# Attention values with stationary value heads, and first expert weights by halves of the columns

## The diff under test

In the values of the attention, a head's values (128 keys by 64) are now the stationary operand and the turned probabilities (128 keys by 128 tokens) the moving one. The two heads of a pair write to partitions 0 to 63 and 64 to 127 of one bank, so that the result comes out turned over. The reciprocals of the denominators are spread over 64 columns for each unit (`spread`), turned over by TensorE in bank 5 (`turn_recip`), copied by ScalarE (`copy_recip`) and multiplied in (`normalise`), once for four pairs; the high and low parts of the result are made there too (`att_high`, `att_low`). The transposes and copies between the attention and the projection are gone. The output weights are loaded with rows in the order of the new layout, by three transfers, and GpSimd waits for another semaphore ahead of the bias tables of group b.

A chunk of w1 is now 256 rows by 1024 columns, in place of 128 rows by 2048: the gate half of all rows goes first (banks 0 and 1), then the linear half (banks 2 and 3). The sigmoid and its product with the gate are made while the second half runs.

```diff
         nslope = at("nslope", [P, 2 * NP + 2], F32, r1 + 90016)
         gain_rows = at("gain_rows", [4, P], F32, r1 + 89504)
-        att_lo = at("att_lo", [P, ND, SEQ], F32R, r1 + 40960)
+        inverse = at("inverse", [P, SEQ], F32, r1 + 151552)
+        lo_places = (r1 + 124928, r1 + 126976, r1 + 149504, *(r1 + 36864 + 2048 * c for c in range(5)))
+        att_lo = [at(f"att_lo{c}", [P, SEQ], F32R, lo_places[c]) for c in range(ND)]
         wout_hi_last = at("wout_hi_last", [P, 2, 2048], F32R, r1 + 90 * KB + 40960)
         norm_out = at("norm_out", [P, 2, 512], F32, r1 + 32768)
         bias_raw = at("bias_raw", [P, 2, 512], F32, r1 + 57344)
...
             def load_w1(i, e, k):
 
-                e = e if isinstance(e, int) else bass.ds(e, 1)
-                src = w1[0, e, k * P:(k + 1) * P, :]
-                src = src if len(src.shape) == 2 else src.rearrange("e p n -> (e p) n")
-                sp.dma_start(ring[slot(i, k)][:, :], src).then_inc(w_in_ring[slot(i, k)], 16)
+                e = slice(e, e + 1) if isinstance(e, int) else bass.ds(e, 1)
+                rows, cols = slice(k % 4 * 2 * P, (k % 4 + 1) * 2 * P), slice(k // 4 * FF, (k // 4 + 1) * FF)
+                src = w1[0, e, rows, cols].rearrange("e (j p) n -> p (e j) n", p=P)
+                sp.dma_start(ring[slot(i, k)][:, :].rearrange("p (j n) -> p j n", j=2), src
+                             ).then_inc(w_in_ring[slot(i, k)], 16)
 
             def load_w2(e, k, c):
...
                 sp.wait_ge(chunk_used, number(i, c) - CH + 1)
 
             wait_half_used(sp, 9)
-            sp.dma_start(wout_sb, w_out[0].rearrange("(k p) n -> p k n", p=P)).then_inc(wout_in, 16)
-            sp.wait_ge(att_turned, 2 * NT)
+            for hh in range(2):
+                sp.dma_start(wout_sb[hh * HD:(hh + 1) * HD, 0:4, :],
+                             w_out[0, hh * 4 * HD:(hh + 1) * 4 * HD].rearrange("(k d) n -> d k n", d=HD)
+                             ).then_inc(wout_in, 16)
+            sp.dma_start(wout_sb[:, 4:8, :], w_out[0, AQ * HD:].rearrange("(k p) n -> p k n", p=P)).then_inc(wout_in, 16)
+            sp.wait_ge(att_lo_done, ND)
...
             head_factors(3)
-            pool.wait_ge(qkv_done, 20)
+            pool.wait_ge(qkt_turned, 13)
             for it in (2, 3):
...
 
+            def copy_recip(g):
+                act.wait_ge(recip_turned, g + 1)
+                act.activation(inverse[:, :], bank(5), ACT.Copy).then_inc(recip_copied, 1)
+
+            def att_high(g):
+
+                act.wait_ge(o_read, g + 3)
+                act.activation(xt_hi[:, g, :], att[g % 4][:, :], ACT.Copy).then_inc(att_hi_done, 1)
+
             def kind_of(n):
 
                 return "a" if n < 32 else "b", n // 16, n % 16
...
                     copy_unit(kind, it, u)
...
                     sink_exp(it, u // UN)
+                if n >= UN and u % UN == 3:
+                    copy_recip(n // UN - 1)
+                if n >= UN and u % UN == 6:
+                    att_high(n // UN - 1)
                 if kind == "b" and u % 2 == 1:
                     hi, loaded, _lo = wout_split(it, u // 8)
...
-                    act.wait_ge(wout_in, 16)
+                    act.wait_ge(wout_in, 48)
                     act.activation(hi[:, piece], loaded[:, piece], ACT.Copy).then_inc(wout_hi_done, 1)
 
-            for t in range(NT):
-                act.wait_ge(att_turned, 2 * t + 2)
-                act.activation(xt_hi[:, :, t * P:(t + 1) * P], bank(2 * t, 2).rearrange("p (k n) -> p k n", k=ND),
-                               ACT.Copy).then_inc(att_copied[0], 1)
-
+            copy_recip(NP - 1)
+            att_high(NP - 1)
             act.wait_ge(bias_in, 64)
             act.activation(bias_rows[:, :, :], bias_raw[:, :, :], ACT.Copy).then_inc(bias_split_hi, 1)
...
             def sigmoid(i):
 
-                act.wait_ge(chunk_used, used(i, W1C - 1))
+                act.wait_ge(chunk_used, used(i, W1C // 2 - 1))
                 if not (isinstance(i, int) and i == 0):
                     act.wait_ge(sig_ready, i)
                 act.activation(arg[:, :], bank(0, 2)[0:CAP, :], ACT.Relu, scale=-1.0, bias=limit[0:CAP, 0:1]
                                ).then_inc(arg_ready, 1)
                 act.wait_ge(arg_ready, i + 1)
                 if not (isinstance(i, int) and i == 0):
-                    act.wait_ge(prod_ready, i)
+                    act.wait_ge(act_ready, i)
                 act.activation(sig[:, :], arg[:, :], ACT.Sigmoid, scale=-ALPHA, bias=limit_arg[0:CAP, 0:1]
                                ).then_inc(sig_ready, 1)
...
                         act_high(i - 1)
                     hi_part(i, c + HI_LEAD)
-                    if c == 7 and first:
-                        x_high(i + 1)
+                    if c == 6:
                         sigmoid(i)
                     elif c == 7:
-                        sigmoid(i)
                         x_high(i + 1)
...
                 dve.reciprocal(recip[:, u8], den[:, u8]).then_inc(recip_ready, 1)
 
-            def normalise(kind, it, s, heads):
-                u8 = slice(8 * s, 8 * s + 8)
-                dve.wait_ge(recip_ready, it * 2 + s + 1)
-                dve.wait_ge(pv_done, it * 2 + s + 1)
-                for hh in heads:
-                    if kind == "a":
-                        col = it * 2 * HD + ((s + 4 * hh) * HD + ATT)
-                    else:
-                        col = (it - 2) * 4 * HD + ((2 * s + hh) * HD + ATT + AQ * HD)
-                    o = bank(6 + s).rearrange("p (i h d) -> p i h d", h=2, d=HD)[:, :, hh, :]
-                    r = recip[:, u8].rearrange("p (i h) -> p i h", h=2)[:, :, hh:hh + 1].to_broadcast([P, NT, HD])
-                    dve.tensor_tensor(qkv[:, :, bass.ds(col, HD)], o, r, ALU.mult).then_inc(o_read, 1)
+            def spread(g):
+
+                dve.wait_ge(recip_ready, g + 1)
+                dve.tensor_copy(att[g % 4][:, :].rearrange("p (u d) -> p u d", d=HD),
+                                recip[:, 8 * (g % 2):8 * (g % 2) + 8].unsqueeze(2).to_broadcast([P, 8, HD])
+                                ).then_inc(recip_spread, 1)
+
+            def normalise(g):
+
+                dve.wait_ge(pv_done, g + 1)
+                dve.wait_ge(recip_copied, g + 1)
+                dve.tensor_tensor(att[g % 4][:, :], bank(6 + g % 2), inverse[:, :], ALU.mult).then_inc(o_read, 1)
+
+            def att_low(g):
+                dve.wait_ge(att_hi_done, g + 1)
+                dve.tensor_tensor(att_lo[g][:, :], att[g % 4][:, :], xt_hi[:, g, :].bitcast(F32), ALU.subtract
+                                  ).then_inc(att_lo_done, 1)
...
...
-                before_it, before_s = (it, 0) if u >= 8 else (it - 1, 1)
-                if before_it >= 0:
-                    before_kind = "a" if before_it < 2 else "b"
+                g = n // UN - 1
+                if g >= 0:
                     if u % UN == 1:
-                        invert(before_kind, before_it, before_s)
-                    elif u % UN in (2, 4):
-                        normalise(before_kind, before_it, before_s, (u % UN // 2 - 1,))
+                        invert("a" if g < 4 else "b", g // 2, g % 2)
+                    elif u % UN == 2:
+                        spread(g)
+                    elif u % UN == 4:
+                        normalise(g)
+                    elif u % UN == 7:
+                        att_low(g)
             invert("b", 3, 1)
-            normalise("b", 3, 1, (0, 1))
-
-            for t in range(NT):
-                dve.wait_ge(att_copied[0], t + 1)
-                cols = slice(t * P, (t + 1) * P)
-                dve.tensor_tensor(att_lo[:, :, cols], bank(2 * t, 2).rearrange("p (k n) -> p k n", k=ND),
-                                  xt_hi[:, :, cols].bitcast(F32), ALU.subtract).then_inc(att_copied[1], 1)
+            spread(NP - 1)
+            normalise(NP - 1)
+            att_low(NP - 1)
...
                 dve.tensor_scalar(lin[:, :], bank(2, 2)[0:CAP, :], -LIMIT, 1.0, ALU.max, ALU.add).then_inc(lin_ready, 1)
 
+            def gate_part(i):
+
+                dve.wait_ge(sig_ready, i + 1)
+                dve.scalar_tensor_tensor(out=sig[:, :], in0=bank(0, 2)[0:CAP, :], scalar=LIMIT, in1=sig[:, :],
+                                         op0=ALU.min, op1=ALU.mult).then_inc(prod_ready, 1)
+
             def activate(i):
                 dve.wait_ge(lin_ready, i + 1)
-                dve.wait_ge(sig_ready, i + 1)
-                dve.scalar_tensor_tensor(out=lin[:, :], in0=lin[:, :], scalar=LIMIT + 1.0, in1=sig[:, :],
-                                         op0=ALU.min, op1=ALU.mult).then_inc(prod_ready, 1)
                 dve.wait_ge(prod_ready, i + 1)
                 if not (isinstance(i, int) and i == 0):
                     dve.wait_ge(act_turned, i)
-                dve.scalar_tensor_tensor(out=act_tok[:, :], in0=bank(0, 2)[0:CAP, :], scalar=LIMIT, in1=lin[:, :],
```

(96 more changed lines are left out.)

## The program it belongs to

```python
x = x + concatenate([out_a, out_b]) @ w_out          # x: 512 tokens x 1024, all float32
hf = rms_norm(x, ffn_norm_g)
x = x + moe_ffn(hf)                                  # top 4 of 32 experts
...
# both head groups: 8 heads each, 64 wide; a: keys within 128 tokens, with a sink; b: strided keys
s = where(valid, q @ k.T * 64 ** -0.5 + bias, -1e30)
m = max(s);  p = exp(s - m);  denom = sum(p)         # a: the sink joins in m and denom
o = (p @ v) / denom
...
# one expert, w1: 1024 x 2048, w2: 1024 x 1024
a = xg @ w1[e] + b1[e]
glu, lin = a[:, :1024], a[:, 1024:]
glu = minimum(glu, 7.0);  lin = clip(lin, -7.0, 7.0)
act = glu * sigmoid(1.702 * glu) * (lin + 1)
y = act @ w2[e] + b2[e]
```

## Baseline

| what | value |
|---|---|
| time, median of 3 runs | 1467.65 us (1466.63 to 1469.74) |
| the profiled execution: its time, its span | 1467.08 us, 1465.2 us |
| PE busy in the span | 1433.7 us (98%) |
| PE weight loads (PEld) | 1157.5 us (79%) |
| DVE busy | 1237.3 us (84%) |
| ACT busy | 1000.1 us (68%) |
| POOL busy | 319.9 us (22%) |
| HBM, mean over the span | 307 GB/s |

### Its profile

One profiled execution on the slowest core, in us unless ns is written; L12 is line 12 of the kernel. 1 busy time (PEld: TensorE's weight loads), 2 busy tenths in 40 slices (PEclk: granted clock), 3 DMA queues, 4 the chain that ended last, 5 costly groups with the idle time before them and its releaser, 6 DMA issues. The chain is left out here.

```text
span 1465.2 us, 20845 instructions
## 1 busy us (share of the span) xinstructions
PE 1433.7 (98%) x7108; PEld 1157.5 (79%) x7108; DVE 1237.3 (84%) x1244; ACT 1000.1 (68%) x851; POOL 319.9 (22%) x153
## 2 busy tenths in 40 slices
PE   8999999799999999999999999999999999999997
PEld 7887778676888888888888888888888888888885
DVE  6666654588999999999999999999999999999994
ACT  6435662345777777777777777777777777777773
POOL 2455261110211111111111122221111111111111
PEclk9999999889999999999999999999999999999999
DMA  7102005196999999999999999999999999999991
GB/s 277 59 0 116 1 1 201 55 360 262 397 383 379 373 376 381 378 378 381 379 373 377 372 374 383 379 377 378 371 375 375 375 376 377 377 379 379 378 350 34
DMA packets 89042, 450.34 MB, mean 307 GB/s; under 512 B 9025, under 2 KB 10065, under 8 KB 56241
## 3 DMA queue, kind: packets, MB, share of 16 engines
q1 hardware_dynamic: 81008, 421.84, 74.1%
q0 software_dynamic: 7392, 25.96, 7.7%
q10 hardware_dynamic: 608, 2.11, 0.4%
HBM read 433.09 MB, written 16.78 MB: 307 GB/s over the span
## 5 line engine op out<-in xcount | busy, mean ns | idle before, releaser
L1258 DVE TENSOR_TENSOR w_lo<-w,w_hi 128x2048 fp32r<-128x2048 f32 x384 | 858.1, 2279 | 0.1
L734 ACT ACTIVATE w_hi<-w 128x2048 fp32r<-128x2048 f32 x384 | 713.9, 1908 | 86.0 <-PE ps L1620 85.4
L1620 PE MATMUL ps<-w_hi,x_hi 128*128 128x512 f32 x1040 | 296.4, 407 | 3.1 <-DVE x_lo L1268 2.3
L1620 PE MATMUL ps<-w_lo,x_hi 128*128 128x512 f32 x1040 | 282.0, 393 | 0.0
L1620 PE MATMUL ps<-w_hi,x_lo 128*128 128x512 f32 x1040 | 280.6, 391 | 0.0
L538 POOL DMA_INDIRECT out<-y_tok,s_idx x32 | 176.0, 5501 | 452.3 <-POOLq L537 452.3
L1620 PEld LDWEIGHTS ps<-w_lo,x_hi 128*128 128x128 f32 x1040 | 197.1, 189 | 42.8
L1620 PEld LDWEIGHTS ps<-w_hi,x_lo 128*128 128x128 f32 x1040 | 196.1, 189 | 42.2
L1620 PEld LDWEIGHTS ps<-w_hi,x_hi 128*128 128x128 f32 x1040 | 186.8, 190 | 49.0 <-issue 13.1
L1620 PE MATMUL ps<-w_hi,act_hi 128*128 128x512 f32 x496 | 154.9, 393 | 1.5 <-issue 1.5
L1620 PE MATMUL ps<-w_hi,act_lo 128*128 128x512 f32 x496 | 154.5, 393 | 0.0
(11 more groups left out here) (258 smaller groups left out, 1416.0 us busy)
## 6 DMA issues: line engine op xcount, KB each, us to landing
w<-in_w SPq DMA_DIRECT2D x384, 1024.0 KB, 7.9
raw<-in_w_in SPq DMA_DIRECT2D x8, 1024.0 KB, 8.8
raw<-in_w_out SPq DMA_DIRECT2D x1, 4096.0 KB, 13.8
acc<-in_x SPq DMA_DIRECT2D x4, 512.0 KB, 4.9
hf_rows<-hf ACTq DMA_DIRECT2D x4, 512.0 KB, 2.8
out<-acc SPq DMA_DIRECT2D x4, 512.0 KB, 3.0
raw<-in_w_in SPq DMA_DIRECT2D x2, 512.0 KB, 7.9
x_tok<-hf_rows,g_idx POOLq DMA_INDIRECT x34, 8.5
```

The lines of the kernel that those rows point to most:

```text
L734: act.activation(w_hi[slot(i, c) % HR][:, :], ring[slot(i, c)][:, :], ACT.Copy).then_inc(hi_done, 1)
L1258: dve.tensor_tensor(w_lo_at[slot(i, c)][:, :], at_c[:, :], w_hi[slot(i, c) % HR][:, :].bitcast(F32), ALU.subtract).then_inc(lo_done, 1)
L1620: last = pe.matmul(bank(b), lhs[:, k, :], rhs[:, cols], start=(begin and j == 0 and m == 0), stop=(end and j == len(pieces) - 1 and m == 2))
```

## On the chip

Change in run time: -0.33%.

The changed kernel takes 1464.21 us (median of 6 runs, 1462.12 to 1465.31), the kernel before 1468.44 us beside it (1466.63 to 1470.06). The ratio is 0.9967, 95% interval 0.9957 to 0.9978: faster by 0.33%, some 4 us, where 21 were forecast.

The account below looks back on a forecast made before the run. TensorE was taken to set the pace in the attention loop and to be fully busy in the experts. Savings of 12 + 6 + 2.6, about 21 us, and nothing from the experts gave 1447 us, range 1437 to 1462.

Parts of the forecast that it names:

- The column halves of the array work together: Attention values: two heads on separate column halves overlap, so 16 passes cost about 1.0 us; period 3.87 to 3.1 us.
- 12 us over the full pairs: Attention loop: a period of 3.1 us in place of 3.87 saves 12 us over the 16 full pairs.
- 0.13 was set: Attention loop: the new transposes of the reciprocals, 4 per four pairs, give back some 0.13 us of the period.
- 6 us over the banded pairs: Attention loop: about 6 us saved over the 16 banded pairs, which have 10 instead of 16 passes.
- 2.6 us where the attention meets the output projection: Loop's end: transposes and copies go; projection, waiting for the last low weights, starts at 224.6 instead of 227.2.
- Everything behind it starts that much earlier: After the attention: everything behind, weight transfers too, starts earlier by the sum of about 21 us.
- Nothing from the expert stage: Expert stage: TensorE busy 300 of 300 us, product and load counts kept; no gain, at worst a few microseconds lost.
- the rival of 9 us: Experts: two-bank groups cost 0.003 us on 3,072 first products; with column halves not overlapping, 1474 us; slower had chance 0.06.

## Afterwards

### Why the prediction was right or wrong

The forecast was 1447 us with a range of 1437 to 1462; the kernel took 1464.21. The direction was right and the size was off by a factor of five.

**Main cause.** Two things that the change adds kept back most of the gain, and they are about equally large.

The first is a copy that was held. The change puts a VectorE copy from SBUF to SBUF, 0.42 us long, into a loop in which GpSimd subtracts output weights for 4.5 us at a time. A copy that comes while the subtraction runs waits until it ends: three of eight lasted 4.17, 2.58 and 4.50 us, each to 0.27 or 0.28 us past GpSimd's end. The copy of the probabilities behind it on VectorE came late, and TensorE stood still. With the spread written as a reduction (0.68 us, never held up) the kernel took 1458.35 us, and with the copy kept and GpSimd's subtractions cut in eight pieces each it took 1460.51 us; the copies then lasted 0.92 us at most. The first shows 5.9 us of the missing gain.

The second is the way of the reciprocals itself: their spread, their four transposes by TensorE and ScalarE's copy of them, once for four pairs. With that way left out of the kernel that has the reduction, the stretch from the first scores to the projection fell from 97.8 to 91.2 us, so it costs 6.6 us (one execution of each).

The Trainium skill, "SBUF — State Buffer", section "Who interferes with whom", has the rule: VectorE in a two-port mode and GpSimd take turns at a shared pair of ports, and the one that comes second "fully blocks"; a copy can enter such a mode, a reduction on this chip cannot. By that rule the trace agrees: 4.17 us for 0.42 us of copy, while the same spread as a reduction ran in 0.68 us in the middle of a GpSimd instruction. That this copy runs in the two-port mode no row shows by itself; it is inferred. The same section says that an instruction with two SBUF inputs meets GpSimd's reads too. The traces agree here as well: the subtraction for the low parts, two SBUF inputs, 0.69 us long in the changed kernel, lasted 1.25 us with the reduction, when it met GpSimd's last 0.7 us, and 2.96 us with the reciprocals' way left out, when it met the last 2.4 us.

**Point by point.**

- *The column halves of the array work together.* Right: 16 loads of values went from 1.86 to 0.85 us, and a full pair from 3.87 to 3.11 us; 3.1 was forecast.
- *12 us over the full pairs.* This is the step that failed. The sum counted TensorE's work and the idle time of ScalarE and did not ask what VectorE's new copy would meet: it put that at nothing. From the first full scores to the last pair's it was 55.8 us before and 53.4 us after: 2.4 us. With the reduction it was 47.9 us, a gain of 7.9 us. The rest of this term was mis-sized. The pair that holds the transposes takes 3.89 us and not 3.11, which is 0.2 us per pair on average where 0.13 was set, and the period without them is already 3.11; without the reciprocals the stretch was 45.5 us, 10.3 us less than before. And the term took 16 pairs at 3.87 us, but there are 15 periods in the stretch, of which the first three took only 2.98, 3.43 and 2.97 us before.
- *6 us over the banded pairs.* Mis-sized: 37.9 us became 36.9. The forecast set no cost for the reciprocals here. Their transposes stand behind VectorE's copy of the pair just turned, since they share its bank:

```profile
132.25 0.70 PE L1479 MATMUL ps<-kta,qta 64*128 64x256 f32 x4
...
134.07 0.63 PE L1520 MATMUL ps<-ident,att 128*128 128x128 f32 x4 [1.12 <-DVE probs_t L994]
...
136.03 0.70 PE L1479 MATMUL ps<-kta,qta 64*128 64x256 f32 x4
```

  In this timeline of the kernel after, that pair takes 3.78 us from scores to scores; with the reciprocals' way left out the same pair takes 2.78 us. The whole stage then takes 34.1 us, a gain of 3.8 us. Why the other 2.2 us were not there is not shown; TensorE's waits for ScalarE's copies of the probabilities, 1.5 us in that trace against 0.3 before, are likely a part of them.
- *2.6 us where the attention meets the output projection, which then waits for GpSimd's last low weights.* Right as a mechanism: with the reduction the projection waits for that subtraction and starts 0.15 us behind its end, and the stretch falls from 14.5 to 12.1 us. In the kernel as it is, the third long copy ends behind GpSimd instead, and the gain is 0.2 us. Two traces of the same attention code differ by 1.6 us in this stretch, so its size is less sure than that of the others.
- *Everything behind it starts that much earlier.* Wrong by some 2 us: TensorE now stands still ahead of the projection (4.17 us, before 0.92), and its first products run at half the clock. From there to the first expert's biases it is 63.6 us, before 61.3; with the reduction, where TensorE idles 2.97 us, still 62.7. The stretch table, first before, then after:

```profile
225.00:230.00 5.00, 5.00 (x35) 4.52 (x33) 4.12 (x4) 3.60 (x4) 0.00 (x0) 1.00 0.15 38
```

```profile
220.00:225.00 5.00, 2.63 (x9) 2.24 (x10) 3.01 (x2) 0.65 (x2) 2.04 (x1) 0.54 0.00 0
225.00:230.00 5.00, 5.00 (x19) 4.00 (x18) 0.69 (x1) 0.58 (x1) 0.00 (x0) 0.78 0.31 86
```

- *Nothing from the expert stage.* Right: from the first to the last expert's biases 1118.9 us before and 1118.7 after, and 1467.60 against 1468.56 us with this part alone, where the interval holds no change. Groups of two banks flow as tightly as groups of four, so the rival of 9 us did not come.

Together: of the 108.1 us from the first scores to the projection the change took away 3.5. The long copies kept back 6.8 more (7.7 us behind the banded pairs, less the 0.9 us by which the reduction makes those longer), and the reciprocals' way 6.6. The remaining 3.7 us of the 20.6 that were summed up were there in none of the kernels.

### What to carry to other kernels

A new VectorE instruction in a loop is priced with what GpSimd runs at that time: a plain SBUF-to-SBUF copy of 0.42 us took up to 4.5 us beside a long GpSimd instruction, and a reduction in its place always 0.68 us. Where the copy must stay, short GpSimd instructions bound its wait, at the cost of their own overhead (4.5 to 5.7 us for eight pieces). When work leaves TensorE's path, look also at what is put into its order instead: each new group of transposes waits for its bank and its input, and here it made the pair that held it 0.8 to 1.0 us longer, where 0.5 us was set.

### What the runs showed of the hardware

- The end of a held-up copy lies 0.27 to 0.28 us behind the end of the GpSimd instruction, three times out of three.
- A wait of TensorE of 3.1 us was followed by about 5.5 us at its lower clock level (granted clock 0.51 from 195 to 200 us); the wait of 1.5 us at the second long copy was not followed by any, the 16 passes behind it took 1.09 us.
- Chunks of weights in rows of 4 KB in place of 8 KB (121,841 packets in place of 89,042) came at the same rate, 377 and 375 GB/s in the steady stretch.
- Eight GpSimd subtractions of 256 columns took 5.73 us, one of 2048 columns 4.5 us.
